# Memory steps of an mLSTM in thirteen parts by head pairs, conv taps by token block, bias rows asked for earlier

**Trace summary.** The page is one execution under the profiler, slowest core; times in us unless marked ns, Lnnn a source line. Parts: engine busy times, 40 slices in busy tenths (PEclk is TensorE's granted clock), DMA queues, the critical chain, the costliest instruction groups (busy, mean ns, idle before and its releaser), DMA issues.

```text
span 1395.2 us, 21505 instructions; the slowest of 8 cores (1386.9 to 1395.2 us)
## 1 busy us (share of the span) xinstructions
PE 1265.6 (91%) x7662; PEld 689.9 (49%) x7662; DVE 712.4 (51%) x1379; ACT 535.5 (38%) x1021; POOL 67.7 (5%) x103
## 2 busy tenths in 40 slices
PE   0678999987889996999999999989999988999998
PEld 0344456655656653666644444444444443444443
DVE  1574232676733345566665423578632464555534
ACT  2473213644522225444433331555411245444202
POOL 1000000000000000000000000000000000000000
PEclk9997999999999999999999999999999998999999
DMA  9967025376593375241454684313617462333602
GB/s 179 243 177 127 1 38 91 49 113 103 96 210 53 70 145 97 40 83 31 84 113 100 170 141 74 61 31 61 152 30 121 79 111 49 72 54 61 106 0 121
DMA packets 35128, 130.38 MB, mean 93 GB/s; under 512 B 2764, under 2 KB 3020, under 8 KB 35024
## 3 DMA queue, kind: packets, MB, share of 16 engines
q0 software_dynamic: 24944, 93.74, 40.5%
q1 hardware_dynamic: 10080, 35.27, 7.8%
HBM read 214.34 MB, written 8.39 MB: 160 GB/s over the span
## 4 chain that ended last, share of the span: by engine, by line
PE 80%; DVE 7%; ACT 5%; DMA 4%; issue 3%; DVEq 0%; POOL 0%; ACTq 0%; SPq 0%; POOLq 0%
PE psum L495 53%; PE psum L1230 10%; PE psum L780 4%; DMA wslot<-w_in 3%; PE psum L1098 3%; PE psum L1310 2%; PE psum L678 2%; ACT sqj L433 1%; DVE C L856 1%; PE psum L471 1%; DVE arena L1100 1%; DVE arena L828 1%; ACT arena L847 1%; PE psum L854 1%; DMA arena<-bada_row 1%
## 5 line engine op out<-in xcount | busy, mean ns | idle before, releaser
L495 PE MATMUL psum<-arena,wslot 128*128 128x512 bf16 (+1 forms) x4640 | 832.0, 340 | 16.6 <-ACT arena L475 7.0
L495 PEld LDWEIGHTS psum<-arena,wslot 128*128 128x128 bf16 x4640 | 453.2, 98 | 378.5 <-issue 37.4
L1230 PE MATMUL psum<-wslot,arena 128*128 128x512 bf16 x704 | 153.4, 379 | 7.2 <-DVE wslot L1182 5.5
L1161 DVE SCALAR_TENSOR_TENSOR arena<-arena,pcol_t 128x1028 f32<-128x1028 f32 (+3 forms) x96 | 115.0, 1198 | 56.0 <-ACT arena L1158 51.0
L1230 PEld LDWEIGHTS psum<-wslot,arena 128*128 128x128 bf16 x704 | 68.3, 98 | 90.9 <-issue 9.9
L1054 ACT ACTIVATE arena<-psum,pcol_t 128x512 bf16<-128x512 f32 (+1 forms) x80 | 47.9, 603 | 162.0 <-PE psum L495 160.9
L433 ACT ACTIVATE sqj<-arena 128x1024 bf16<-128x1024 f32 (+1 forms) x49 | 51.6, 1054 | 151.9 <-DVE arena L1233 101.6
L1163 ACT ACTIVATE arena<-arena 128x1028 f32<-128x1028 f32 (+3 forms) x48 | 47.4, 988 | 126.1 <-DVE arena L1161 126.1
L1148 ACT ACTIVATE arena<-psum 128x512 f32<-128x512 f32 (+1 forms) x110 | 52.4, 512 | 24.7 <-DVE arena L1145 13.1
L1058 DVE TENSOR_TENSOR arena<-psum,arena 128x512 f32<-128x512 f32 (+1 forms) x40 | 23.4, 585 | 73.1 <-PE psum L495 72.1
L1098 PE MATMUL psum<-wslot,arena 128*128 128x512 bf16 (+1 forms) x272 | 60.3, 379 | 0.2
(11 more groups left out here) (176 smaller groups left out, 1075.0 us busy)
## 6 DMA issues: line engine op xcount, KB each, us to landing
wslot<-w_in POOLq DMA_DIRECT2D x32, 1024.0 KB, 11.9
arena<-xin SPq DMA_DIRECT2D x32, 512.0 KB, 15.5
wslot<-w_ada POOLq DMA_DIRECT2D x12, 1024.0 KB, 14.0
wslot<-w_up_a POOLq DMA_DIRECT2D x10, 1024.0 KB, 10.3
wslot<-w_up_g POOLq DMA_DIRECT2D x10, 1024.0 KB, 13.4
wslot<-w_down POOLq DMA_DIRECT2D x8, 1024.0 KB, 9.7
y<-arena SPq DMA_DIRECT2D x16, 512.0 KB, 2.6
xt<-xin SPq DMA_DIRECT2D x15, 512.0 KB, 4.9
```

The source lines that it names most:

```text
L495: S.op("pe", lambda e: e.matmul(psum[:, b, 0:n], lhsT=wv[:, k, wcol0:wcol0 + 128], rhs=src[:, k, t0:t0 + n], start=(k == 0), stop=(k == 7) ...
L1161: S.op("dve", lambda e: e.scalar_tensor_tensor(out=t3[:, e0:e1], in0=a_s[:, s_ + e0:s_ + e1], scalar=pcol[:, cw + s_:cw + s_ + 1], in1=t3[ ...
L1230: S.op("pe", lambda e: e.matmul(psum[:, b, :], lhsT=act_t[jj][:, t0:t0 + 128], rhs=wv[:, jj % 8, :], start=(jj == 0), stop=(jj == NFF - 1) ...
```

**Starting point.**

| what | value |
|---|---|
| time, median of 3 runs | 1396.6 us (1396.12 to 1420.54) |
| profiled execution, its own time | 1396.78 us |
| span of its slowest core | 1395.2 us (cores 1386.9 to 1395.2 us) |
| busy over the span: TensorE, VectorE, ScalarE | 1265.6 us (91%), 712.4 us (51%), 535.5 us (38%) |
| first memory stage, 250 to 391 us: TensorE, VectorE, ScalarE busy; granted clock | 121.16, 101.09, 70.46 us; 0.96 |
| second memory stage, 886 to 999 us: the same | 102.81, 88.16, 62.88 us; 0.98 |
| mean granted TensorE clock of the slowest core | 0.976 |

**Reference program.**

```python
D_MODEL, BATCH, SEQ = 1024, 4, 4096
MLSTM_HEADS, MLSTM_DQK, MLSTM_DV, CHUNK, CONV_K, D_FF = 4, 128, 256, 128, 3, 2816

def mixer(h, w_in, b_in, conv_mix_w, mlstm_head_g, w_proj_conv, w_proj_mlstm, w_out):
    proj = h @ w_in + b_in                                               # (B,S,N_IN)
    xin, bg, cg, q, k, v, o, ig, fg, gate_c, gate_m = jnp.split(proj, _split_points(), axis=-1)
    y_conv = bg * causal_dwconv(cg * xin, conv_mix_w)                    # 3 taps
    p_conv = y_conv @ w_proj_conv
    hm = mlstm_chunkwise(to_heads(q, 128), to_heads(k, 128), to_heads(v, 256), ...)
    hm = sigmoid(o) * rmsnorm(hm, mlstm_head_g)                          # per head
    p_mlstm = hm @ w_proj_mlstm
    z = sigmoid(gate_c) * p_conv + sigmoid(gate_m) * p_mlstm
    return z @ w_out

# mlstm_chunkwise, per chunk of 128 tokens and head:
#   num = (weights * q k^T) v + s_inter * q C_prev ; den likewise with n_prev
#   C_next = s_old * C + s_new * (w k)^T v ;  n_next = s_old * n + s_new * sum(w k)
#   h = num / max(|den|, exp(-m))

def reference(x, c, ...):
    mod = silu(c) @ w_ada + b_ada                                        # (B, 6D)
    sh1, sc1, gt1, sh2, sc2, gt2 = split(mod, 6)
    h = rmsnorm(x, g_norm_mix) * (1.0 + sc1) + sh1
    x = x + gt1 * mixer(h, ...)
    h = rmsnorm(x, g_norm_ffn) * (1.0 + sc2) + sh2
    x = x + gt2 * conv_ffn(h, w_up, conv_ffn_w, w_down)
    return rmsnorm(x, g_final)
```

**Patch.** Three things change. A bias row is asked for right after the addition that used the one before, and no more at its own use. The three conv taps are applied to each token block right behind its evacuation, where they ran once over all tokens behind the last block. And the state product with its update, the scaling of the old state and the final transposes are cut in two, by pairs of heads or halves, with the steps' places in the stream moved a little.

```diff
--- before.py
+++ after.py
@@ -409,10 +409,12 @@
 
         r_bada = Res("badabc")
 
+        def ask_bada(n):
+            row0 = {4: 0, 5: 512, 10: 1024, 11: 1536}[n]
+            S.dma("sp", badabc, badar_d[:, row0:row0 + 512].partition_broadcast(128), writes=[r_bada])
+
         def ada_bcast(n, dst, r_dst, half):
             si = load_w("ada", n * T)
-            row0 = half * 512 + (0 if n < 6 else 1024)
-            S.dma("sp", badabc, badar_d[:, row0:row0 + 512].partition_broadcast(128), writes=[r_bada])
             b = next_bank()
             for k in range(8):
                 S.op("pe", lambda e: e.matmul(psum[:, b, :], lhsT=scolbc[:, k, :], rhs=wslot[si][:, k, :], start=(k == 0), stop=(k == 7)),
@@ -420,6 +422,8 @@
             S.op("dve", lambda e: e.tensor_tensor(out=dst[:, half * 512:(half + 1) * 512], in0=psum[:, b, :], in1=badabc, op=ALU.add),
                  reads=[r_bank[b], r_bada], writes=[r_dst])
             free_w(si)
+            if n < 11:
+                ask_bada({4: 5, 5: 10, 10: 11}[n])
 
         def gain(dst, r_dst, sc0, g0):
             S.op("dve", lambda e: e.scalar_tensor_tensor(out=dst[:], in0=modc[:, sc0:sc0 + 8], scalar=1.0, in1=pcol[:, g0:g0 + 8],
@@ -829,8 +833,8 @@
                                                                  scalar=wG[0:p, c * 4 + h:c * 4 + h + 1], in1=maskf[0:p, 0:p], op0=ALU.mult, op1=ALU.mult),
                          reads=[r_bank[b], r_gout, r_const], writes=[r_Sm[j]])
 
-            def at_old(c):
-                for h in range(4):
+            def at_old(c, hh):
+                for h in hh:
                     S.op("act", lambda e: e.activation(out=Cb[:, h, :], in_=C32[:, h, :], func=AF.Identity, scale=sold[:, c * 4 + h:c * 4 + h + 1]),
                          reads=[r_C32[h], r_gout], writes=[r_Cb[h]])
 
@@ -847,9 +851,9 @@
                 S.op("act", lambda e: e.activation(out=Xs[0][0:p], in_=psum[0:p, XB:XB + 4, 0:257], func=AF.Copy),
                      reads=r_bank[XB:XB + 4], writes=[r_Xs[0]], own=True)
 
-            def at_new(c):
+            def at_new(c, hh):
                 p = chunks[c][1]
-                for h in range(4):
+                for h in hh:
                     pb = XB + h
                     S.op("pe", lambda e: e.matmul(psum[:, pb, 0:257], lhsT=ktok[0:p, c, h * 128:(h + 1) * 128], rhs=vaug[0:p, c, h, :], start=True, stop=True),
                          reads=[r_ktok[c], r_v[c]], writes=[r_bank[pb]])
@@ -890,10 +894,10 @@
                     S.op("act", lambda e: e.activation(out=hm[jh][0:p, h * 256:(h + 1) * 256], in_=Xs[0][0:p, h, 0:256], func=AF.Identity, scale=f4[j][0:p, h:h + 1]),
                          reads=[r_Xs[0], r_f4[j]], writes=[r_hmb[jh]])
 
-            def at_D(c):
+            def at_D(c, halves):
                 j = c % 4
                 t0, p, _ = chunks[c]
-                for half in range(2):
+                for half in halves:
                     b = next_bank()
                     for kk in range(4):
                         k = half * 4 + kk
@@ -946,22 +950,23 @@
             def unit_c(j):
                 S.op("dve", lambda e: e.tensor_copy(out=u_t[:, T0:T0 + 2], in_=uhalo[:, j, :]), reads=[r_uh], writes=[r_u])
 
+                cw = PC_CW + j * 3
+
                 def ev(b, t0, n):
                     S.op("dve", lambda e: e.scalar_tensor_tensor(out=u_t[:, 2 + t0:2 + t0 + n], in0=psum[:, b, 0:n],
                                                                  scalar=pcol[:, PC_B + 16 + j:PC_B + 17 + j], in1=xs_t[:, t0:t0 + n], op0=ALU.add, op1=ALU.mult),
                          reads=[r_bank[b], r_pc, r_xs], writes=[r_u])
-
-                def after():
-                    if first:
+                    if first and t0 == T0:
                         S.op("dve", lambda e: e.tensor_scalar(out=u_t[:, 2 + T0:2 + T0 + HAL], in0=u_t[:, 2 + T0:2 + T0 + HAL],
                                                               scalar1=pcol[:, PC_FLAG:PC_FLAG + 1], scalar2=None, op0=ALU.mult), reads=[r_u, r_pc], writes=[r_u])
-                    S.op("dve", lambda e: e.tensor_copy(out=uhalo[:, j, :], in_=u_t[:, NT:NT + 2]), reads=[r_u], writes=[r_uh])
-                    cw = PC_CW + j * 3
-                    S.op("dve", lambda e: e.tensor_scalar(out=t3_t[:, T0:NT], in0=u_t[:, 2 + T0:NT + 2], scalar1=pcol[:, cw + 2:cw + 3], scalar2=None, op0=ALU.mult),
+                    S.op("dve", lambda e: e.tensor_scalar(out=t3_t[:, t0:t0 + n], in0=u_t[:, 2 + t0:2 + t0 + n], scalar1=pcol[:, cw + 2:cw + 3], scalar2=None, op0=ALU.mult),
                          reads=[r_u, r_pc], writes=[r_t3])
                     for s_ in (1, 0):
-                        S.op("dve", lambda e: e.scalar_tensor_tensor(out=t3_t[:, T0:NT], in0=u_t[:, s_ + T0:NT + s_], scalar=pcol[:, cw + s_:cw + s_ + 1],
-                                                                     in1=t3_t[:, T0:NT], op0=ALU.mult, op1=ALU.add), reads=[r_u, r_pc, r_t3], writes=[r_t3])
+                        S.op("dve", lambda e: e.scalar_tensor_tensor(out=t3_t[:, t0:t0 + n], in0=u_t[:, s_ + t0:s_ + t0 + n], scalar=pcol[:, cw + s_:cw + s_ + 1],
+                                                                     in1=t3_t[:, t0:t0 + n], op0=ALU.mult, op1=ALU.add), reads=[r_u, r_pc, r_t3], writes=[r_t3])
+
+                def after():
+                    S.op("dve", lambda e: e.tensor_copy(out=uhalo[:, j, :], in_=u_t[:, NT:NT + 2]), reads=[r_u], writes=[r_uh])
                     if j % 4 == 3:
                         free_w(cur[("c", j // 4)])
                 yield from proj_blocks(cur[("c", j // 4)], (j % 4) * 128, hT, rd_h, tbs, ev, after=after)
@@ -992,6 +997,8 @@
                 yield
 
             S.reuse([r_bada], hooks["F"])
+            if first:
+                ask_bada(4)
             units = [unit_x(0), unit_c(0)]
             for j in range(1, 8):
                 units += [unit_x(j), unit_b(j - 1)] + ([unit_ada(j + 3)] if first else []) + [unit_c(j)]
@@ -1001,11 +1008,12 @@
 
 
             lo, hi = (0, 1), (2, 3)
-            parts = [(-0.7, at_K), (-0.7, at_A), (0.2, at_X), (0.3, at_new), (0.3, at_den), (0.45, lambda c: at_sq(c, lo)), (0.55, lambda c: at_sq(c, hi)),
-                     (0.65, at_f), (0.75, lambda c: at_hm(c, lo)), (0.85, lambda c: at_hm(c, hi)), (1.45, at_D)]
-            per = nblk / (nch + 0.6)
+            parts = [(-0.75, at_K), (-0.65, at_A), (0.1, at_X), (0.3, lambda c: at_new(c, lo)), (0.3, at_den), (0.4, lambda c: at_new(c, hi)),
+                     (0.45, lambda c: at_sq(c, lo)), (0.55, lambda c: at_sq(c, hi)), (0.7, at_f), (0.8, lambda c: at_hm(c, lo)), (0.9, lambda c: at_hm(c, hi)),
+                     (1.45, lambda c: at_D(c, (0,))), (1.55, lambda c: at_D(c, (1,)))]
+            per = nblk / (nch + 0.65)
             todo = [((c + f) * per, i, fn, c) for c in range(nch) for i, (f, fn) in enumerate(parts)]
-            todo += [((c + 0.5) * per, 99, at_old, c + 1) for c in range(-1, nch - 1)]
+            todo += [((c + f) * per, 99, lambda c, hh=hh: at_old(c, hh), c + 1) for c in range(-1, nch - 1) for f, hh in ((0.5, lo), (0.6, hi))]
             todo.sort(key=lambda t: t[:2])
             state["resv"] = set(range(XB, XB + 4))
             nd = 0
```

**Outcome.** New time over old: 1.0069, so slower.

| what | before | after |
|---|---|---|
| time, median | 1396.8 us | 1406.3 us |
| ratio, 95% interval | | 1.0069 [1.0057, 1.0082] |
| VectorE busy over the span | 712.4 us, 1379 instructions | 727.2 us, 1451 instructions |
| TensorE busy over the span | 1265.6 us | 1264.6 us |

The account below looks back on a forecast made before the run. TensorE was taken to bound the two memory stages, with gaps, so 30 us at most could be won. The terms 9 + 2 - 3 - 1 = 7 us gave 1389.5 us, range 1381 to 1399 us.

Parts of the forecast that it names:

- the share of busy time taken as slack: Both memory stages: VectorE, at 110 of 141 and 92 of 113 us, stays off the path on average.
- the added work: Conv taps by block: 48 more instructions in the first stage, 24 in the second, estimated at 9 and 4 us of VectorE.
- VectorE's added work on the path: Both memory stages: taps by block queue behind state updates on VectorE, costing about 1 us.
- the wait behind the numerator copy: State product behind ScalarE's copy, 7.2 us in the second stage and 2.2 in the first: nearly all 9 us go.
- The bias rows: Gate bias rows asked for earlier gain nothing, as the previous addition must free the buffer; the 3.7 us wait stays.
- 9 + 2 - 3 = 8 us: Memory parts: 9 us of copy waits gone, 2 us from splitting state update and transposes, a third returning as VectorE waits.
- VectorE emptying the four free banks late: Second stage, VectorE 82% busy: it evacuates the banks late and TensorE waits more, 1401 us; chance of slower 0.02.

**Why the prediction was wrong: VectorE's added work went into the time nearly one for one.**

The kernel was forecast at 1389.5 us, 7 us faster, with 1399 us as the upper end, and took 1406.3 us, ratio 1.0069 [1.0057, 1.0082].

**The main cause.** The conv taps by token block give VectorE 48 more instructions in the first memory stage, and these cost it 10.7 us there (37.3 us of taps instead of 26.6 us for the same columns; its busy time in the stage on core 5 is 112.7 us, and 103.5 us with the taps whole). That work lands on the path: the stage is 151.9 us long in the mean of the eight cores, and 140.8 us with the taps whole and all else as changed. With that kernel the time was 1392.2 us, 14 us less. With the same pieces all behind the last block, in the old order, it took 1403.3 us. With the taps whole and eight idle operations of 1.28 us, whose results are overwritten, put into the first stage, 10.3 us of VectorE work, it took 1401.5 us: by the ratios 9.1 us of time for 10.3 us of work, and the stage is 9.5 us longer. So the work, not the order, carries most of the loss.

**The step that failed: the share of busy time taken as slack.** The prediction put the added work at 9 us in the first stage and 4 us in the second, and that was near (10.7 and 5.3 us by the durations of the taps; 14.8 us more busy time over the whole span). It then reasoned that VectorE, busy for 110 of 141 us, "stays off the path on average", and charged about 1 us. The measured price was 14 us for both stages, 12 of them in the first: with the taps whole in the first stage alone the kernel took 1393.6 us. This term, VectorE's added work on the path, was put at 1 us and is the one that turned a gain into a loss. In this stage TensorE waits for VectorE and VectorE for TensorE by turns (with the change VectorE's evacuations of the b projection alone waited 10.9 us for TensorE's blocks), so the mean busy share did not tell the slack. With the change VectorE is idle for 40 of 153 us, and the work still costs time: against the taps whole, TensorE's time without work rose on core 5 from 18.0 to 25.8 us, its waits on VectorE's results from 13.5 to 19.2 us and those on ScalarE's from 4.2 to 6.5 us. The other part on this core is 3.7 us more busy time for the same 989 recorded matmuls, at a granted clock of 0.94 instead of 0.95. The sign was already in the profile before: in the first stage the waits of TensorE on VectorE's results (3.6 us for the transposes' evacuation, 2.8 and 1.6 us for those of the b and c projections, 3.7 us for the last bias addition and others) summed to 14.1 us of its 19.6 us of waits.

**The second step that failed: the wait behind the numerator copy.** The prediction took the copy's own 1.02 us against one projection block of about 1.7 us that the new places put between the numerator and the state product, and expected nearly all of 9.4 us of waits to go. They became 11.9 us. One half of the reasoning held. In the second stage of core 5 before, three of the eight copies began within 0.2 us of the numerator's end and still made TensorE wait, 3.5 of the 7.2 us; at the new places no copy of that stage that began so promptly did. What it left out is the copy's place in ScalarE's queue, behind the head scalings of the chunk before, and these wait for small results of VectorE. In the trace of the change one numerator was finished at 925.3 us and its copy began at 929.2 us, because the small result stood behind the taps of a block in VectorE's queue. Before, two of the eight copies of this stage came behind head scalings, for 2.3 us of TensorE's waits; with the change it was five of them, for all of the 7.4 us. With the taps whole at the new places it was two again, and the waits of both stages summed to 7.7 us; with the taps by block at the old places they summed to 14.9 us. So the places shorten these waits and VectorE's added work lengthens them. The new places also bring the scalings (from 0.75 and 0.85 to 0.8 and 0.9 of a chunk) and the next numerator (from 0.2 to 0.1) closer together; whether that costs anything no run shows.

**What was right.** The bias rows gain nothing: SyncE issues the last load 0.09 us after the addition that frees the buffer, in both orders, and TensorE's wait behind that row was 3.7 us before and 3.3 us after. The load itself takes 9.8 and 9.6 us; whether a second buffer would help was not tried. The memory steps in thirteen parts at their new places do help: with them and without the new taps the kernel was 0.31% faster, 4.3 us (with the bias rows moved too, which the trace shows to change nothing). The gain lies in the second stage, 111.2 us instead of 114.5 us in the mean of the cores; the first is as long as it was. The prediction had given these parts 9 + 2 - 3 = 8 us. It also named a way to fail that is near what happened, VectorE emptying the four free banks late, but priced it at 1401 us and looked for it in the second stage, where the pieces cost about 2 us against 11 us in the first.

**The fixed cost.** In this trace an f32 scalar_tensor_tensor took 487, 751 and 1288 ns for 258, 512 and 1028 columns, which is about 1.04 ns for each column and 218 ns for each instruction. The Trainium skill, page "VectorE: DVE Perf Modes", section "The TRN2 errata — SBUF-src ops pay a fixed extra latency per instruction", says that small tiles pay the exposed latency once each, and advises tiles of at least 512 elements. The trace agrees that a fixed part is paid per instruction: it is 218 of the 487 ns of a 258-column piece. The same section has (N + 151)/0.96 ns for an f32 tensor_tensor; by that an estimate for 258 columns is 426 ns, and the measured 487 ns of this other operation is the number to use.

**What stays open.** Whether the order costs anything beside the work: the times of the change and of the pieces behind the last block differ by 0.17%, within their intervals. In the traces the change's order is 2.2 us longer in the first stage (151.9 against 149.7 us) and 1.3 us shorter in the second (113.2 against 114.5 us), and no run isolates why. In the second stage VectorE's 5.3 us of added work cost 2.0 us with the change, 3.3 us with the pieces behind the last block and 4.1 us with each block's pieces one block later; what gives more than half of it back in the change is open. Which of the new places wins the 4 us was not tried one by one.

**What to carry to other kernels.**

Where two engines wait for each other through a few buffers, price added work on either of them at full cost, and do not read slack from a mean: with VectorE 73% busy the first stage paid 11.1 us for 10.7 us of work, and with VectorE 80% busy the second paid 2.0 us for 5.3 us. Cutting an elementwise operation into pieces pays its fixed part, here 218 ns, once more for each piece, and it must buy back more than that in waits. Before moving a step to get ahead of a wait, look at what stands before its releaser in that engine's queue, and not only at the releaser's own length.

**What the runs showed of the hardware that was not expected.**

An idle 1.28 us VectorE operation, eight times in a stage of some 142 us in which the engine was busy for 73% of the time, cost 9.1 us out of 10.3. The granted clock of that stage on core 5 was 0.96 before, 0.95 with the taps whole, 0.94 with the change and 0.93 with the idle operations, and TensorE's busy time for the same 989 recorded matmuls went from 123.7 us (taps whole) to 127.4 us (the change) and 126.3 us (idle operations). The clock alone does not account for the loss, though. On core 0 of the same execution of the change the stage had a granted clock of 0.99 and TensorE was busy for less time than before (121.1 and 122.6 us), and the stage was still 7.8 us longer (149.4 and 141.6 us), with 28.3 us without work in place of 19.0 us.
